# A third buffer for modulation weights, their products in other places of TensorE's order, and w_in in three transfers

**Profiler page.** How to read it: one execution, slowest core, us unless ns; L and a number is a source line. 1 busy time by engine, 2 the same in 40 slices (tenths; PEclk the granted TensorE clock), 3 DMA queues, 4 the chain that set the end, 5 groups by cost and what they waited for, 6 DMA issues and landing times.

```text
span 913.0 us, 12916 instructions; the slowest of 8 cores (906.5 to 913.0 us)
## 1 busy us (share of the span) xinstructions
PE 746.7 (82%) x3716; PEld 346.9 (38%) x3716; DVE 556.5 (61%) x821; ACT 449.9 (49%) x846; POOL 297.7 (33%) x350
## 2 busy tenths in 40 slices
PE   0249576857896954857999999999999999999996
PEld 0024222313332324323454545445454544444443
DVE  0023684537789687558888888888888862223222
ACT  1134762726784754447666666666666642111111
POOL 1011294181366294413343434343433330000000
PEclk9967787969876865779999999999999999999998
DMA  9999808823772534476962121212121235443431
GB/s 182 179 196 201 157 8 147 131 75 96 185 168 90 127 92 100 117 154 149 164 109 47 24 47 24 47 24 47 24 47 24 47 60 182 115 116 94 131 100 70
DMA packets 58230, 93.53 MB, mean 102 GB/s; under 512 B 29584, under 2 KB 38172, under 8 KB 57392
## 3 DMA queue, kind: packets, MB, share of 16 engines
q0 software_dynamic: 10544, 35.52, 24.1%
q1 hardware_dynamic: 47064, 55.56, 22.6%
q10 hardware_dynamic: 552, 1.62, 0.6%
HBM read 101.87 MB, written 19.53 MB: 133 GB/s over the span
## 4 chain that ended last, share of the span: by engine, by line
PE 70%; DVE 6%; DMA 6%; issue 6%; ACT 5%; POOL 3%; another core or an unknown queue 1%; SPq 0%; DVEq 0%; ACTq 0%; POOLq 0%
PE ps L538 35%; PE ps L561 17%; PE ps L456 5%; DMA sb_stage<-w_ada 4%; PE ps L501 3%; PE ps L437 3%; PE ps L400 2%; DMA x1scr<-sb_xh 2%; POOL sb_pAB L1314 1%; PE ps L398 1%; PE ps L552 1%; PE ps L470 1%; DVE sb_rt L1114 1%; ACT sb_junk L654 1%
## 5 line engine op out<-in xcount | busy, mean ns | idle before, releaser
L538 PE MATMUL ps<-sb_h2raw,sb_wu 128*128 128x512 bf16 (+1 forms) x1760 | 335.3, 352 | 6.3 <-DVE sb_acc L1163 3.2
L538 PEld LDWEIGHTS ps<-sb_h2raw,sb_wu 128*128 128x128 bf16 x1760 | 165.8, 97 | 175.2 <-issue 9.4
L1385 POOL TENSOR_TENSOR sb_fT<-sb_acc 128x510 bf16<-128x510 f32 (+1 forms) x110 | 122.5, 1113 | 222.6 <-ACT sb_acc L803 173.7
L799 ACT ACTIVATE sb_acc<-ps,sb_beff,sb_vecs 128x510 f32<-128x510 f32 x176 | 133.9, 777 | 76.1 <-PE ps L538 75.4
L1159 DVE SCALAR_TENSOR_TENSOR sb_acc<-ps,sb_vecs,sb_acc 128x510 f32<-128x510 f32 (+1 forms) x220 | 143.1, 668 | 46.4 <-ACT sb_acc L799 46.4
L1163 DVE SCALAR_TENSOR_TENSOR sb_acc<-ps,sb_vecs,sb_acc 128x510 f32<-128x510 f32 (+1 forms) x220 | 136.5, 663 | 0.1
L561 PE MATMUL ps<-sb_wdA,sb_fT 128*128 128x512 bf16 x576 | 126.9, 379 | 0.0
L456 PE MATMUL ps<-sb_hT,sb_w_in_sb 128*128 128x512 bf16 (+1 forms) x320 | 78.6, 416 | 21.0 <-DVE sb_rt L1114 15.7
L1175 DVE SCALAR_TENSOR_TENSOR sb_rt<-ps,sb_stats,sb_G 128x1024 f32<-128x1024 f32 x16 | 20.5, 1284 | 110.6 <-ACT sb_stats L635 110.6
L561 PEld LDWEIGHTS ps<-sb_wdA,sb_fT 128*128 128x128 bf16 x576 | 56.4, 98 | 68.0
L501 PE MATMUL ps<-sb_w_out_sb,sb_mixT 128*128 128x512 bf16 x272 | 71.4, 431 | 11.0 <-ACT sb_mixT L756 9.5
(11 more groups left out here) (155 smaller groups left out, 811.8 us busy)
## 6 DMA issues: line engine op xcount, KB each, us to landing
sb_stage<-w_ada POOLq DMA_DIRECT2D x6, 2048.0 KB, 44.3
sb_wu<-w_up POOLq DMA_DIRECT2D x22, 512.0 KB, 6.3
sb_x1l<-x1scr SPq DMA_DIRECT2D x17, 512.0 KB, 5.2
yp<-sb_x1l SPq DMA_DIRECT2D x16, 512.0 KB, 3.9
sb_xn<-xp SPq DMA_DIRECT2D x11, 512.0 KB, 12.4
sb_wdA<-w_down POOLq DMA_DIRECT2D x1, 4608.0 KB, 33.3
sb_xr<-xp SPq DMA_DIRECT2D x8, 512.0 KB, 7.0
x1scr<-sb_xr SPq DMA_DIRECT2D x8, 512.0 KB, 4.7
```

What stands on the lines that cost most here:

```text
L538: ins = pe.matmul(ps[:, 2 * (n % 4) + h, 0:N], lhsT=wu[:, j % 4, kk, h, :], rhs=h2T[:, kk, c0:c0 + N], start=(kk == 0), stop=(kk == 7))
L799: act.activation(out=u_acc(n, h), in_=u_ps(n, h, 0), func=AF.Identity, scale=v_ffn(h, j, 2), bias=bias).then_inc(a_acc, 1)
L1385: g.tensor_tensor(out=fT[:, j, c0:c0 + N], in0=acc[:, n % 3, 0, 0:N], in1=acc[:, n % 3, 1, 0:N], op=ALU.mult).then_inc(g_f, 1)
```

**Old kernel.**

- median of 3 runs: 913.04 us (912.25 to 913.35)
- the profiled execution, its own time: 914.52 us
- its span, slowest core (core 3; the others 906.5 to 912.5): 913.0 us
- TensorE busy, share of the span: 746.7 us, 82%
- VectorE / ScalarE / GpSimd busy: 556.5 / 449.9 / 297.7 us
- chain that ended last: PE 70%, DVE 6%, DMA 6%, issue 6%, ACT 5%, POOL 3%
- TensorE busy in 0 to 40, 40 to 70, 70 to 100 us: 0.41, 16.40, 27.59 us
- TensorE busy in 100 to 140, 140 to 175, 175 to 215 us: 23.93, 25.40, 28.69 us
- DMA engines' busy share in 0 to 40, 40 to 70 us: 0.99, 1.02

**Computes.**

```python
mod = silu(c) @ w_ada + b_ada                      # 1024 -> 6 * 1024, one row per sequence
sh1, sc1, ga1, sh2, sc2, ga2 = split(mod, 6)
h = rms(x, g_pre1) * (1 + sc1) + sh1
u = h @ w_in                                       # 1024 -> 1536: xb (512), gb (512), pb (512)
xc = causal_dwconv(xb)                             # 4 taps
hr = rglru(xc)                                     # two gate products, then a scan over time
lru_out = hr * gelu(gb)
pz = (multiscale_pool(pb) @ w_pool) * pool_scale
m = concat(lru_out, pz) @ w_out
x = x + ga1 * rms(m, g_post1)
h2 = rms(x, g_pre2) * (1 + sc2) + sh2
up = causal_dwconv(h2 @ w_up)                      # 1024 -> 2 * 2816, 3 taps
x = x + ga2 * rms((gelu(up[:, :2816]) * up[:, 2816:]) @ w_down, g_post2)
```

**Patch.** A third buffer for `w_ada` parts (`stage2`) lies in the space of `w_out`; `w_out` itself is fetched once part 2 has been used. Part 2 is multiplied between the transposes of tile 1 (`T`) and `Q(1, 0)`, parts 4 and 5 ahead of tile 0's first `W`, and their `ev_ada` on VectorE move ahead of tile 0's first residual. Parts 3, 4 and 5 are fetched after other products than before. `w_in` comes in three transfers of 1 MB (in bfloat16), its columns reordered so that the first holds what `Q(k, 0)` and `Q(k, 1)` use; `shift_in` and `ev_bin` are split in three likewise and put among the gates of tile 0, and the gates no longer wait for the last of them. SyncE fetches tile 1's rows of x after the first `Q` product, and `load_xr(0, 0)` and what follows after the first `P`.

```diff
         stage = at("stage", 7936, [128, 2, 8, 1024], BF16)
+        stage2 = at("stage2", 68160, [128, 8, 1024], BF16)
         bada = at("bada", 40960, [12, 512])
...
         d_gb = [sem("d_gb%d" % i) for i in range(4)]
-        d_ada = [sem("d_ada%d" % i) for i in range(2)]
-        d_win = [sem("d_win%d" % i) for i in range(2)]
+        d_ada = [sem("d_ada%d" % i) for i in range(3)]
+        d_win = [sem("d_win%d" % i) for i in range(3)]
         d_wg, d_wpool, d_wout = sem("d_wg"), sem("d_wpool"), sem("d_wout")
...
         def ada_bank(pi):
-            return {1: 4, 3: 6, 4: 4, 5: 4}.get(pi, 0)
+            return {1: 4, 2: 6, 4: 4}.get(pi, 0)
+        ADA_SLOT = (0, 1, 2, 0, 1, 0)
+        def ada_slot(pi):
+            return (stage2[:] if ADA_SLOT[pi] == 2 else stage[:, ADA_SLOT[pi]]), d_ada[ADA_SLOT[pi]], 16 * ADA_SLOT[:pi + 1].count(ADA_SLOT[pi])
+        def win_at(c):
+            return 2 * (c % 4) + c // 4 if c < 8 else c
+        def bin_bank(b):
+            return b % 2
...
                 need(a_silu, 1)
-                need(d_ada[pi % 2], 16 * (pi // 2 + 1))
+                wada, done, cnt = ada_slot(pi)
+                need(done, cnt)
                 if pi == 2:
+                    need(a_th, 4)
+                elif pi == 3:
                     need(a_T, 8)
-                elif pi == 3:
-                    need(a_th, 4)
                 elif pi == 4:
...
                 elif pi == 5:
-                    need(v_ada, 5)
+                    need(a_Z, 4)
                 if pi in (1, 4):
...
                         for k in range(8):
-                            ins = pe.matmul(ps[:, lo, c * 17:(c + 1) * 17], lhsT=stage[:, pi % 2, k, c * 128:(c + 1) * 128], rhs=silu[:, k, :],
+                            ins = pe.matmul(ps[:, lo, c * 17:(c + 1) * 17], lhsT=wada[:, k, c * 128:(c + 1) * 128], rhs=silu[:, k, :],
                                             start=(k == 0), stop=(k == 7))
...
                     for k in range(8):
-                        ins = pe.matmul(ps[0:17, lo + half, :], lhsT=silu[:, k, :], rhs=stage[:, pi % 2, k, half * 512:(half + 1) * 512],
+                        ins = pe.matmul(ps[0:17, lo + half, :], lhsT=silu[:, k, :], rhs=wada[:, k, half * 512:(half + 1) * 512],
                                         start=False, stop=(k == 7))
...
                 need(d_win[b], 16)
-                for c in ((0, 1, 2, 3, 4, 5, 6, 7), (8, 9, 10, 11))[b]:
+                need(a_T, 4)
+                if b == 2:
+                    need(v_bin, 1)
+                for c in range(4):
                     for k in range(8):
-                        ins = pe.matmul(ps[:, 6 + b, (c % 8) * 17:(c % 8 + 1) * 17], lhsT=w_in_sb[:, c, k, :], rhs=shT[:, k, :], start=(k == 0), stop=(k == 7))
+                        ins = pe.matmul(ps[:, bin_bank(b), c * 17:(c + 1) * 17], lhsT=w_in_sb[:, 4 * b + c, k, :], rhs=shT[:, k, :], start=(k == 0), stop=(k == 7))
                 ins.then_inc(p_bin, 1)
...
                 need(v_oh, 1)
-                need(v_ada, pi + 1)
+                need(v_ada, {0: 1, 2: 4, 3: 4}[pi])
                 need(a_bc, WIDE[pi])
...
                 need(a_T, sub(k, i) - 1)
+                if k == 1:
+                    need(v_bin, 3)
                 for c in range(8):
...
                 N = seqs(k)[0]
-                need(d_win[1], 16)
+                need(d_win[2], 16)
                 need(a_gg, 4 * k + 3 + g // 2)
...
                 N = seqs(k)[0]
-                need(d_win[0], 16)
+                need(d_win[q // 2], 16)
                 if q < 2:
...
                     for kk in range(8):
-                        ins = pe.matmul(ps[:, 2 + 2 * (q % 2) + half, 0:N], lhsT=w_in_sb[:, 4 * half + q, kk, :], rhs=hT[:, kk, 0:N],
+                        ins = pe.matmul(ps[:, 2 + 2 * (q % 2) + half, 0:N], lhsT=w_in_sb[:, win_at(4 * half + q), kk, :], rhs=hT[:, kk, 0:N],
                                         start=(kk == 0), stop=(kk == 7))
...
                 pe.wait_ge(g_xcb, 4 * k + q + 1)
-                need(v_bin, 2)
                 need(a_th, 4 * k + q)
...
                 if k == 1:
-                    need(v_ada, 4)
+                    need(v_ada, 3)
                 for gate in range(2):
...
                 if k == 0 and i == 2:
+                    need(v_ada, 5)
+                if k == 0 and i == 3:
                     need(v_ada, 6)
...
             Q(0, 1)
-            shift_in(1)
             for k in range(NT):
                 gates(k, 0)
+                if k == 0:
+                    shift_in(1)
                 if k == 1:
...
                 gates(k, 2)
-                if k >= 1:
+                if k == 0:
+                    shift_in(2)
+                else:
                     Z(k - 1, 0)
...
                         T(1, i)
+                    ada(2)
                     Q(1, 0)
                     Q(1, 1)
-                    ada(2)
                     ada(3)
                     continue
-                W(k - 1, 0)
-                W(k - 1, 1)
                 if k == 1:
...
                     ada(5)
+                W(k - 1, 0)
+                W(k - 1, 1)
                 W(k - 1, 2)
...
                 if k < NPT:
-                    need(v_bin, 2)
+                    need(v_bin, 3)
                     act.activation(out=extp[:, g % 2, 15:15 + TM], in_=ps[:, 2 + g, :], func=AF.Identity, bias=bF[:, 8 + g, 0:1]).then_inc(a_P, 1)
...
                 if k < NPT:
-                    need(v_bin, 1)
+                    need(v_bin, 1 + q // 2)
                     act.activation(out=extc[:, q % 2, 3:3 + TM], in_=ps[:, b, :], func=AF.Identity, bias=bF[:, q, 0:1])
...
             act.dma_start(out=sel[:].rearrange("p a b -> p (a b)"), in_=sel_d).then_inc(d_sel, 16)
+            act.dma_start(out=xn[:, 1, :], in_=src_x(0, 1)).then_inc(d_xn[1], 16)
+            act.dma_start(out=x0b[:, 1, :], in_=src_x(0, 3)).then_inc(d_x0[1], 16)
             for r, pi in enumerate((0, 2, 3, 5)):
                 act.dma_start(out=row_of(pi), in_=gvec_d[r:r + 1, :].to_broadcast([17, D])).then_inc(d_gb[r], 16)
-            act.dma_start(out=xn[:, 1, :], in_=src_x(0, 1)).then_inc(d_xn[1], 16)
-            act.dma_start(out=x0b[:, 1, :], in_=src_x(0, 3)).then_inc(d_x0[1], 16)
             def resF_last():
...
                 v.wait_ge(p_bin, b + 1)
-                if b == 1:
-                    v.tensor_copy(out=bF[:, 8:12, :], in_=ps[:, 7, 0:68].rearrange("p (c s) -> p c s", c=4)).then_inc(v_bin, 1)
-                    return
-                c = ch.inc(v.tensor_copy(out=bF[:, 0:8, :], in_=ps[:, 6, 0:136].rearrange("p (c s) -> p c s", c=8)))
+                src = ps[:, bin_bank(b), 0:68]
+                if b == 2:
+                    v.tensor_copy(out=bF[:, 8:12, :], in_=src.rearrange("p (c s) -> p c s", c=4)).then_inc(v_bin, 1)
+                    return
+                need(d_vecs, 16)
+                src = src.rearrange("p (q h s) -> p h q s", q=2, h=2)
+                ch.inc(v.tensor_copy(out=bF[:, 2 * b:2 * b + 2, :], in_=src[:, 0]))
+                c = ch.inc(v.tensor_copy(out=bF[:, 4 + 2 * b:6 + 2 * b, :], in_=src[:, 1]))
                 v.wait_ge(v_ch, c)
                 taps = vecs[:, V_CONV:V_CONV + 24].rearrange("p (q k) -> p q k", k=6)
-                c = ch.inc(v.tensor_tensor(out=dvec[:, 24:28], in0=bF[:, 0:4, 0], in1=taps[:, :, 3], op=ALU.mult))
+                d = dvec[:, 24 + 2 * b:26 + 2 * b]
+                c = ch.inc(v.tensor_tensor(out=d, in0=bF[:, 2 * b:2 * b + 2, 0], in1=taps[:, 2 * b:2 * b + 2, 3], op=ALU.mult))
                 v.wait_ge(v_ch, c)
-                v.tensor_tensor(out=dvec[:, 24:28], in0=dvec[:, 24:28], in1=taps[:, :, 4], op=ALU.add).then_inc(v_bin, 1)
+                v.tensor_tensor(out=d, in0=d, in1=taps[:, 2 * b:2 * b + 2, 4], op=ALU.add).then_inc(v_bin, 1)
...
                         resid(k - 2, 3)
-                    if q == 1 and k == 1:
-                        ev_ada(2)
+                    if q == 0 and k == 1:
                         ev_ada(3)
...
                         n1(k + 1, 1)
-                    if q == 1 and k == 0:
-                        ev_bin(1)
+                    if q in (0, 3) and k == 0:
+                        ev_bin(1 + q // 3)
                     if q == 2 and k >= 2:
...
                     n2(k - 2, 3)
+                if k == 1:
+                    ev_ada(4)
+                    ev_ada(5)
                 resid(k - 1, 0)
...
                 scan(k, 1)
-                if k == 1:
-                    ev_ada(4)
-                    ev_ada(5)
+                if k == 0:
+                    ev_ada(2)
                 resid(k - 1, 1)
...
             def ada(pi):
-                need(p_ada, pi - 1)
-                g.dma_start(out=stage[:, pi % 2], in_=w_ada[PARTS[pi]].rearrange("k p n -> p k n")).then_inc(d_ada[pi % 2], 16)
+                if pi > 2:
+                    need(p_ada, (1, 2, 4)[pi - 3])
```

(22 more changed lines are left out.)

**After the run.** Change in run time: -1.0%.

The kernel after takes 903.68 us (median of 4, 902.11 to 905.38), the kernel before beside it 913.19 us: a ratio of 0.9898 (95% interval 0.9876 to 0.9920), 9.5 us less. 898 us with 889 to 906 had been forecast. The profiled execution of the kernel after took 902.11 us, the shortest of the four; its slowest core, core 0, spans 900.6 us. A few executions of a program show one die at a lower clock and take 6 to 10% longer; the times given here leave them out.

What follows compares the result with a forecast made beforehand. Up to about 345 us the kernel was taken as bound by waits between transfers, TensorE and the other engines, not TensorE's work. Gains of 6.5 us (start) and 8.3 us (tile 1), about 15 us, gave 898 us, range 889 to 906.

Steps and rivals of the forecast that it cites:

- The start: TensorE's first w_in products and tile 0's first gates: two waits shrink or go, 6.5 to 7.5 us, counted as 6.5 us.
- The wait for the first transfer: TensorE's 6.57 us wait for the first 2 MB of w_in shrinks to about 1 us, limited by tile 0's transposed rows.
- The wait of 1.98 us for a bias: At tile 0's first gates, TensorE's 1.98 us wait for a bias that they don't need goes.
- Tile 1's rows out of the way of the weights: At the start, fetching tile 1's x rows later helps shorten the first w_in wait; the later fetch may hand back a part.
- The forecast's risk: DMA queues, full at the start, bring tile 1's rows or part 5 over 15 us late, stalling tiles 0 and 1: about 916 us.
- Part 2 in the gap ahead of tile 1's products: Part 2 before Q(1, 0) should bring little, because GpSimd's chain sets the next gates.
- Parts 4 and 5 ahead of the first W: Tile 1: moving both parts ahead of W removes 13.9 us, 5.6 us come back, 8.3 us remain.
- Behind the first W: From tile 0's first W to tile 2's first gates, 52.1 us falls to the next tile's 38.2 us: 13.9 us go.
- The cost in front of W: Ahead of W, parts cost TensorE about 1.8 and 5.8 us, 1.97 us hiding an existing wait: 5.6 us come back.

**Why the prediction was right, and what it left out.**

The forecast was 898 us, 15 us less than before; measured were 903.68 us, 9.5 us less, inside the range of 889 to 906 us.

**The main cause of the gain: two waits taken off the path, about 7.6 us each on the median core of the traced executions.** One is the wait of TensorE for the first transfer of `w_in` at the start; the other is the mutual wait of TensorE and VectorE at parts 4 and 5 of the modulation weights in tile 1 (9.77 us of TensorE and then 11.02 us of VectorE on the slowest core before). The median of the eight cores' spans fell by 15.6 us, 7.7 us of it by tile 1's first gates (144.2 to 136.5 us) and 7.6 us more by tile 2's (222.6 to 207.3 us). With parts 4 and 5 put back alone the kernel took 908.27 us. With the first products waiting for 2 MB, the gate weights fetched behind them and tile 1's rows of x fetched early it took 909.90 us; with the rows early and nothing else undone, 902.58 us. Neither gain contains the other: the first of these kernels kept the early start, and the second kept the short stretch from `W`, tile 0's products with `w_out`, to the next gates.

**The start, forecast at 6.5 us: right in size.** The wait for the first transfer was to shrink from 6.57 to about 1 us, to the point where the transposed rows of tile 0 become the limit; it is 1.42 us on core 0, now the slowest, for just these rows, and 1.25 us in the median. The wait of 1.98 us for a bias was to go, and went. The first shift product came 6.5 us earlier in the median. The first gates came 10.9 us earlier (81.9 to 71.0), more than forecast, but tile 1's transposes only 7.7 us: two of the three shift pieces, 0.96 us each, and a wait of 1.34 us for the second tile of conv results now stand between the gates.

**Tile 1's rows out of the way of the weights, counted as a help: wrong.** Fetching them early again gave 902.58 us, the same time, so the shorter first transfer does it without their help. The forecast's risk, that the full DMA queues would bring these rows or part 5 more than 15 us late, did not come about either: part 5 had no idle time in front of it on any core, and tile 1's transposes waited for VectorE.

**Part 2 in the gap ahead of tile 1's products, forecast to bring little: right.** From tile 1's transposes to its first gates the median core takes 36.7 us after, 36.8 us before; the gates wait for GpSimd's conv results in both (6.86 us before, 9.47 us after, on the slowest core).

**Parts 4 and 5 ahead of the first W, forecast to save 8.3 us net: right for the median core, mis-sized for the one that counts.** Behind the first W 13.9 us were to go; at the slowest core 14.9 us went, 37.3 us to the next gates instead of 52.1. The cost in front of W is the term that failed. It was forecast at 5.6 us. From tile 1's first gates to the first W the median core took 5.3 us more than before, the slowest 11.1 us more. Part 5 was priced at 5.8 us from rows at full clock, although part 5 itself had taken 10.7 us on the slowest core before the change. On six cores it now took 5.6 us; on cores 0 and 6 the granted clock fell to its lower level at the end of part 4, and part 5 took 10.5 us. These two cores were the slowest, 900.6 and 899.0 us against 894.5 us and less. With part 4 moved into an idle stretch 35 us earlier, part 5 took 5.6 us on all eight cores and the kernel took 898.22 us.

The missing 4.9 us at the slowest core turn the forecast of 15 us into 10, and 9.5 us were measured. That the two agree so well is partly luck: the traced execution gained 12.4 us at the slowest core, 6.1 us at the start, 3.8 us around parts 4 and 5, and 2.5 us behind tile 2's first gates, which the forecast did not have and no run explains.

"Six of eight cores" holds for one execution, the fastest of four. In the other three the median core spans 896.6 to 897.4 us against 893.1 us there, while with part 4 moved it spans 893.0 to 893.8 us in all four executions. So the lower clock probably met more cores in the others; that is read from spans, no trace of them shows it.

Two smaller things share in the spread. TensorE starts part 1 between 53.1 and 57.6 us, depending on the core, and core 0 was last; that is 3 us of its lag behind the median. And the saving on that core is not all lost to the clock, since before the change its part 5 took 10.7 us at the lower level as well, behind an idle stretch of 9.8 us. Before the change four cores had that, and the other four ran only the first half of part 5 at the lower level (7.7 to 7.9 us).

Not settled: why the clock falls on some cores and not on others, with the same instructions and the same short waits in front. It was two cores of eight in the kernel after, six with tile 1's rows fetched early, and five with 2 MB first as well. That the fall at this place goes with part 4 directly ahead of part 5 is shown for one traced execution of each: with part 4 moved away it came on no core. Whether an idle stretch of the same 1.8 us in place of part 4 would do the same was not tried.

**What to carry to other kernels.**

Price a moved piece of work at the clock that it will meet on the unluckiest core, when the metric is the slowest of several. In this kernel a stretch of 64 products of 17 columns counted as busy in the profile, yet on some cores the clock fell behind it, and the dense products that followed took 10.5 us instead of 5.6. Moving the narrow products to where TensorE idled anyway took the fall away; where a trace shows such a fall, this move is worth a try. And compare the cores' spans before reading one core's trace: a spread that has grown (from 6.5 to 9.6 us here) tells that a part of the gain was lost on some of them.

**What was not expected of the hardware.**

- The clock fell while TensorE was nearly always busy: on core 0 it was busy 6.39 of the 7 us between 165 and 172 us, with 64 products of 17 columns among them, and the granted clock went from 1.00 (155 to 160 us) over 0.77 (165 to 172 us) to 0.56 (172 to 180 us). Such a set of products takes 1.77 us at full clock and 1.86 us at the lower level (part 1 on core 0 at 57.62 us, granted clock 0.50 from 56 to 60 us), so the cost shows in what follows them.
- 2 MB of x rows on SyncE's queue, issued some 6 to 16 us earlier into DMA engines that are busy with weights, did not move the end (902.58 against 903.68 us).
